# A hybrid attention layer on eight cores: value panel ahead of the memory panels, a new order of fillers in the stick-breaking sweep, and half of its copies on ScalarE

**Trace summary.** One profiled execution on the slowest core, in us unless ns is written; L12 is line 12 of the kernel. 1 busy time (PEld: TensorE's weight loads), 2 busy tenths in 40 slices (PEclk: granted clock), 3 DMA queues, 4 the chain that ended last, 5 costly groups with the idle time before them and its releaser, 6 DMA issues.

```text
span 263.6 us, 3384 instructions; the slowest of 8 cores (257.5 to 263.6 us)
## 1 busy us (share of the span) xinstructions
PE 241.8 (92%) x1371; PEld 206.4 (78%) x1371; DVE 167.3 (63%) x228; ACT 116.4 (44%) x153; POOL 2.9 (1%) x19
## 2 busy tenths in 40 slices
PE   7999999999599999996698979998999999997891
PEld 7777899999498877683586758898888888885780
DVE  1458638148937699496878889885736195107823
ACT  4557596144141499445162452414573431142322
POOL 4000000000000000000000000000000000000000
PEclk9998888998679999999589999998899999999999
DMA  6999981999025550252068000059940004091002
GB/s 176 320 311 341 336 269 27 318 309 316 4 68 184 228 119 0 45 196 119 0 190 286 4 1 2 0 162 230 311 175 2 0 0 159 6 277 37 0 2 81
DMA packets 10191, 36.99 MB, mean 140 GB/s; under 512 B 1216, under 2 KB 4288, under 8 KB 7616
## 3 DMA queue, kind: packets, MB, share of 16 engines
q1 hardware_dynamic: 9744, 36.48, 43.7%
q10 hardware_dynamic: 432, 0.29, 0.5%
HBM read 35.20 MB, written 0.52 MB: 136 GB/s over the span
## 4 chain that ended last, share of the span: by engine, by line
PE 40%; DVE 26%; DMA 15%; ACT 11%; issue 3%; SPq 3%; DVEq 0%; ACTq 0%
PE ps L496 27%; DMA m_raw<-in_mem_t 8%; DVE wlo L1177 6%; ACT whi L872 4%; DMA wraw<-in_w_in 3%; PE ps L843 3%; DVE keep L1328 3%; DMA nat<-in_mem 3%; SPq L377 2%; DMA nat<-in_x 2%; PE ps L790 2%; DVE beta L1334 1%; DVE nat L1149 1%; ACT mt L872 1%; ACT k_stack L872 1%
## 5 line engine op out<-in xcount | busy, mean ns | idle before, releaser
L496 PE MATMUL ps<-whi,ht 128*128 128x512 f32 (+1 forms) x224 | 49.1, 371 | 1.2 <-ACT whi L872 0.8
L1177 DVE TENSOR_TENSOR wlo<-wraw,whi 128x2048 fp32r<-128x2048 f32 x16 | 36.5, 2288 | 11.9 <-ACT whi L872 11.7
L496 PEld LDWEIGHTS ps<-whi,ht 128*128 128x128 f32 x224 | 38.0, 195 | 7.2 <-ACT whi L872 1.0
L872 ACT ACTIVATE whi<-wraw 128x2048 fp32r<-128x2048 f32 (+1 forms) x24 | 33.5, 1409 | 10.0 <-DMA wraw<-in_w_in 4.1
L496 PE MATMUL ps<-ht,whi 128*128 128x512 f32 x128 | 32.3, 399 | 0.0
L496 PEld LDWEIGHTS ps<-ht,whi 128*128 128x128 f32 x128 | 23.2, 188 | 5.3 <-issue 0.8
L496 PE MATMUL ps<-wlo,ht 128*128 128x512 f32 (+1 forms) x112 | 26.9, 387 | 0.0
L496 PEld LDWEIGHTS ps<-wlo,ht 128*128 128x128 f32 x112 | 20.5, 206 | 3.5
L496 PE MATMUL ps<-vhi,ht 128*128 128x264 f32 x128 | 19.1, 309 | 0.0
L549 PE MATMUL ps<-ht,whi 128*128 128x512 f32 x64 | 18.6, 423 | 0.3
L496 PEld LDWEIGHTS ps<-vhi,ht 128*128 128x128 f32 x128 | 18.4, 216 | 0.0
(11 more groups left out here) (259 smaller groups left out, 373.6 us busy)
## 6 DMA issues: line engine op xcount, KB each, us to landing
wraw<-in_w_in SPq DMA_DIRECT2D x14, 1024.0 KB, 7.8
nat<-in_x SPq DMA_DIRECT2D x4, 1024.0 KB, 10.0
x_raw<-in_x_t SPq DMA_DIRECT2D x7, 512.0 KB, 12.9
out_raw<-in_w_out SPq DMA_DIRECT2D x3, 1024.0 KB, 13.9
wraw<-in_w_mem_kv SPq DMA_DIRECT2D x2, 1024.0 KB, 20.1
m_raw<-in_mem_t SPq DMA_DIRECT2D x1, 1024.0 KB, 20.9
vraw<-in_w_in SPq DMA_DIRECT2D x1, 1024.0 KB, 24.7
nat<-in_mem SPq DMA_DIRECT2D x1, 1024.0 KB, 6.7
```

The source lines that it names most:

```text
L496: last = pe.matmul(dst, stat(i, k), move(j, k), start=(n == 0), stop=(n == 3 * KT - 1))
L872: return act.activation(dst, src, f, **kwargs)
L1177: dve.tensor_tensor(wlo[:, slot, :, :], wraw[:, slot, :, :], whi[:, slot, :, :].bitcast(F32), ALU.subtract).then_inc(w_lo, 1)
```

**Old kernel.**

| what | before |
|---|---|
| median time of 2 runs | 265.47 us |
| the profiled execution's own time | 265.27 us |
| its span (slowest core; all: 257.5 to 263.6) | 263.6 us |
| TensorE matmul busy | 241.8 us (92%) |
| VectorE busy | 167.3 us (63%) |
| ScalarE busy | 116.4 us (44%) |
| TensorE clock granted on that core, mean | 0.936 |
| DMA | 36.99 MB, mean 140 GB/s |

**Computes.**

```python
h = rmsnorm(x, g_pre)
u = h @ w_in                                   # 1024 x 4104
q_m, k_m, v_m, o_m, z_m, i_m, f_m, q_s, k_s, v_s, z_s, q_c, z_c = split(u)
# mLSTM: 4 heads x 128, causal conv(4) + SiLU on q and k, running maximum as stabiliser
q_m2, k_m2 = split(silu(causal_dwconv(concat(q_m, k_m))))
h_m = mlstm_chunkwise(q_m2, k_m2, v_m, i_m + i_bias, f_m + f_bias)
y_m = sigmoid(o_m) * head_rmsnorm(h_m, g_mlstm_head) * silu(z_m)
# stick-breaking: 4 heads x 64, strictly causal
z = q_s k_s^T * scale;  sp = softplus(z)
suffix = reverse_cumsum(-sp) + sp              # of the keys behind, up to the query
a = exp(z - sp + suffix);  h_s = a v_s
y_s = head_rmsnorm(h_s, g_sb_head) * silu(z_s)
# memory: 4 heads x 64, softmax over 256 tokens
k_c, v_c = split(rmsnorm(mem, g_mem) @ w_mem_kv)
h_c = softmax(q_c k_c^T * scale) v_c
y_c = head_rmsnorm(h_c, g_mem_head) * silu(z_c)
out = x + rmsnorm(concat(y_m, y_s, y_c) @ w_out, g_post)
```

**Change tried.** The value panel and the rows of x in natural layout are loaded ahead of the memory panels, and the value groups are computed before the memory's. The factors of the tokens (8 tiles) and of the memory (2 tiles) are computed and spread apart. The memory products stand between the steps of the gate chain. Panels change their slots, and z_s, z_c are loaded behind the low parts of three heads. The scores of the sweep take the low part of the queries over all 128 rows (head and copy) instead of 64. The sweep has another order of fillers, with half_tile(1, 1) behind the first scores. The first half of the turned share of each head leaves bank 6 by ScalarE, the second half by VectorE as before. ScalarE takes up the high parts and the gates' exponentials at other places.

```diff
 SLOTS = 4
-SLOT_OF = {"k_s": 0, "mem_k": 1, "mem_v": 2, "v_s": 3, "q_s": 0, "q_c": 1, "k_m0": 2, "q_m0": 3, "z_s": 0, "z_c": 1,
-           "q_m1": 2, "k_m1": 3, "v_m0": 0, "v_m1": 1, "o_m0": 2, "o_m1": 3, "z_m0": 2, "z_m1": 3, "out3": 0}
+SLOT_OF = {"k_s": 0, "v_s": 3, "mem_k": 1, "mem_v": 0, "q_s": 2, "q_c": 3, "k_m0": 1, "q_m0": 0, "z_s": 2, "z_c": 3,
+           "q_m1": 1, "k_m1": 0, "v_m0": 2, "v_m1": 3, "o_m0": 0, "o_m1": 1, "z_m0": 0, "z_m1": 1, "out3": 2}
 PANELS = list(SLOT_OF)
...
+BANK = {"k_s00": 0, "k_s01": 1, "k_s10": 2, "k_s11": 3}
+BANK |= {f"v_s{t}": (4 + t) % 6 for t in range(NT)}
+BANK |= {"mem_k0": 0, "mem_k1": 1, "mem_v0": 2, "mem_v1": 3}
 BANK |= {"q_sc": 2, "k_m00": 0, "k_m01": 1, "k_m10": 2, "k_m11": 3, "q_m0": 0, "q_m1": 1, "z_sc": 2, "q_m2": 3,
...
                 x_piece(i)
+            panel("v_s")
+            sp.dma_start(gw_raw[:, :, :], w_gate).then_inc(s_gw, 16)
+
+            def natural(i):
+                t0, t1 = NATURAL[i]
+                sp.dma_start(nat[NATURAL_IN[i]][:, :, :], mem3 if t0 == NT else x3[:, t0:t1, :]
+                             ).then_inc(s_nat[NATURAL_IN[i]], 16)
+
+            for i in range(4):
+                if i >= 2:
+
+                    sp.wait_ge(sq_act, i - 1)
+                    sp.wait_ge(sq_dve, i - 1)
+                natural(i)
             panel("mem_k")
             sp.dma_start(m_raw[:, :, :], mem_t).then_inc(s_mt, 16)
+            sp.dma_start(gate_par[:, :], gate_in).then_inc(s_gate, 16)
             panel("mem_v")
-            panel("v_s")
-            sp.dma_start(gw_raw[:, :, :], w_gate).then_inc(s_gw, 16)
-
-            for i, (t0, t1) in enumerate(NATURAL):
-                if i >= 2:
-
-                    sp.wait_ge(sq_act, i - 1)
-                    sp.wait_ge(sq_dve, i - 1)
-                sp.dma_start(nat[i % 2][:, :, :], mem3 if t0 == NT else x3[:, t0:t1, :]).then_inc(s_nat[i % 2], 16)
-            sp.dma_start(gate_par[:, :], gate_in).then_inc(s_gate, 16)
+
+            sp.wait_ge(bc_done, 1)
+            natural(4)
             def low_keys(h):
...
-            for name in PANELS[4:PANEL_NO["q_m1"]]:
+            for name in PANELS[4:PANEL_NO["z_s"]]:
                 panel(name)
-            for h in range(H):
+            for h in range(H - 1):
                 low_keys(h)
+            panel("z_s")
+            panel("z_c")
+            low_keys(H - 1)
             for name in PANELS[PANEL_NO["q_m1"]:PANEL_NO["z_m0"]]:
                 panel(name)
...
+            wait_high("v_s")
+            pe.wait_ge(gw_hi, 1)
+            pe.wait_ge(gw_lo, 1)
+
+            def spread_factors(tiles, b):
+
+                for first in range(tiles.start, tiles.stop, 4):
+                    some = slice(first, min(first + 4, tiles.stop))
+                    for part in range(2):
+                        last = pe.matmul(bank(b + (first - tiles.start) // 4, P * (some.stop - first)), ones_r[:, :],
+                                         diag[part][:, some, :], start=(part == 0), stop=(part == 1))
+                last.then_inc(bc_done, 1)
+
+            for t in range(NT):
+                tokens(f"v_s{t}", "v_s", t)
+                if t == 5:
+                    pe.wait_ge(diag_ready, 2)
+                    spread_factors(slice(0, NT), 6)
+
             for k in range(KT):
                 pe.wait_ge(lo_done, len(KEY_PIECES) + k + 1)
                 for n in range(2):
...
             pe.wait_ge(lf_ready, 1)
+            pe.wait_ge(bc_ready, 1)
             pe.matmul(bank(7, OWN * H, H), tri[:, 0, :], lf[:, 0:OWN, :], start=True, stop=False, skip_group_check=True)
             pe.matmul(bank(7, OWN * H), ones[:, :], lf_behind[:, :, :], start=False, stop=False, skip_group_check=True)
             pe.matmul(bank(7, H, NT * H), tri[:, 1, :], lf[:, OWN, :], start=False, stop=True, skip_group_check=True
                       ).then_inc(sums_done, 1)
-            tokens_pair("q_sc", "q_s", OWN, LOW)
-
-            def half_tile(a, half, first=0, end=3 * KT):
-                features(f"k_m{a}{half}", f"k_m{a // 2}", a % 2, slice(HALF * half, HALF * half + HALF), first, end)
-
-
-            half_tile(0, 0, 0, KT)
+            for n in range(2):
+                features(f"mem_k{n}", "mem_k", n, slice(0, NM), LOW, src=mtp)
...
-            half_tile(0, 0, KT, LOW)
-
+            tokens("mem_v0", "mem_v", 0, LOW)
+            tokens("mem_v1", "mem_v", 1)
+
+            pe.wait_ge(diag_ready, 4)
+            pe.wait_ge(bank_free[4], 2)
+            spread_factors(slice(NT, NT + 2), 4)
             pe.wait_ge(mrow_ready, 1)
...
+            tokens_pair("q_sc", "q_s", OWN)
+
+            def half_tile(a, half, first=0, end=3 * KT):
+                features(f"k_m{a}{half}", f"k_m{a // 2}", a % 2, slice(HALF * half, HALF * half + HALF), first, end)
...
                     pe.matmul(bank(4 + n), q_hi[:, h, :], k[:, keys], start=True, stop=False)
-                    pe.matmul(bank(4 + n), head_part(qs_lo, h)[:, h, :], head_part(k, h)[:, keys], start=False,
-                              stop=(n == 0))
+                    pe.matmul(bank(4 + n), qs_lo[:, h, :], k[:, keys], start=False, stop=(n == 0))
...
             sb_scores(0)
+            half_tile(1, 1)
+
+            sb_turn(0, 0)
+            sb_scores(1)
+            sb_turn(0, 1)
             own_queries(0)
             own_queries(1)
             part_of("z_sc", "z_s", 0)
-            sb_turn(0, 0)
-            sb_scores(1)
-            part_of("z_sc", "z_s", 1)
-            sb_turn(0, 1)
-            part_of("z_sc", "z_s", 2)
-            own_queries(2)
-
             sb_turn(1, 0)
             sb_scores(2)
-            own_queries(3)
             sb_turn(1, 1)
-            key_part(2, 0, 0)
+            part_of("z_sc", "z_s", 1)
+            part_of("z_sc", "z_s", 2)
             sb_values(0)
-            key_part(2, 0, 1)
+            own_queries(2)
             sb_turn(2, 0)
             sb_scores(3)
+            sb_turn(2, 1)
+            own_queries(3)
+            key_part(2, 0, 0)
+            key_part(2, 0, 1)
+
+            sb_turn(3, 0)
             key_part(2, 0, 2)
-            sb_turn(2, 1)
+            sb_turn(3, 1)
             key_part(2, 1, 0)
-            key_part(2, 1, 1)
-
-            sb_turn(3, 0)
-            key_part(2, 1, 2)
-            sb_turn(3, 1)
-            key_part(3, 0, 0)
             sb_values(1)
             for part in (1, 2):
-                key_part(3, 0, part)
+                key_part(2, 1, part)
             turn_sums()
+            half_tile(3, 0)
             half_tile(3, 1)
...
+            def sb_turned(h):
+
+                act.wait_ge(t_done, 2 * h + 1)
...
+                func(shares[h % 2][:, 0:HALF], bank(6), ACT.Copy).then_inc(t_copied, 1)
...
             own_rs = rsx[:, OWN:OWN + 1]
-            conv_sigmoid(0)
             sb_keep(0)
             sb_beta(0)
+            conv_sigmoid(0)
+            high("z_c")
+            sb_turned(0)
+            sb_keep(1)
+            sb_beta(1)
+            high("q_m1")
             conv_first(1)
             conv_first(2)
             conv_first(3)
-            high("q_m1")
-            sb_keep(1)
-            sb_beta(1)
+            sb_turned(1)
+            sb_keep(2)
+            sb_beta(2)
             act.wait_ge(pj_done, G["z_sc"] + 1)
             func(gates[:, HALF:D], bank(BANK["z_sc"]), ACT.Sigmoid, scale=own_rs).then_inc(zsc_sig, 1)
             high("k_m1")
             conv_sigmoid(2)
             conv_sigmoid(3)
-            sb_keep(2)
             conv_first(4)
-            sb_beta(2)
+            sb_turned(2)
+            sb_keep(3)
+            sb_beta(3)
             conv_first(5)
             conv_sigmoid(4)
             conv_sigmoid(5)
-            sb_keep(3)
-            sb_beta(3)
             high("v_m0")
+            sb_turned(3)
             high("v_m1")
+            conv_sigmoid(1)
...
             high("o_m0")
             conv_sigmoid(6)
+            high("o_m1")
             conv_first(7)
-            high("o_m1")
             conv_sigmoid(7)
...
+            dve.wait_ge(factors_ready, 1)
+            diagonals(slice(0, NT))
+            for t in range(4):
+                values_out(t)
             low("mem_k")
+            values_out(4)
             for k in range(KT):
...
+            values_out(5)
+            dve.wait_ge(ks_copied, 4)
+            dve.wait_ge(bc_ready, 1)
+            dve.tensor_tensor(k_s[:, :, :], k_s[:, :, :], rs_bc[:, :].unsqueeze(1).broadcast_to([P, 2, S]), ALU.mult
+                              ).then_inc(ks_scaled, 1)
+            values_out(6)
             low("mem_v")
...
             low("q_m0")
-            conv_scale(0)
             dve.wait_ge(mem_scores_done, 1)
             chain(dve.tensor_reduce(mx[:, :], ps[:, 4 * HALF:6 * HALF].rearrange("p (h m) -> p h m", h=H), AX_X,
                                     ALU.max))
             dve.tensor_scalar(nmx[:, :], mx[:, :], -(DA ** -0.5), None, ALU.mult).then_inc(mx_ready, 1)
```

(148 more changed lines are left out.)

58 lines of the change are left out of this document (26 added, 32 removed).

**Forecast.** TensorE, busy 92% of the span, was taken to set the time, through its waits and the clock it then gets. 265.5 - 5.5 - 3.5 + 2 = 258.5 us, range 252 to 265.

**After the run.** New time over old: 1.0343, so slower.

The changed kernel took 274.4 us (median of 11 runs, 272.85 to 276.56) against 265.31 us for the kernel before (median of 10). The ratio is 1.0343, with an interval of 1.0299 to 1.0388: slower by 3.4%, or 9.1 us. In some runs of the experiments the clock granted to TensorE was 0.81 from about 80 to 230 us on some or all cores, which makes them some per cent longer; the times of `e1`, `e3` and `e4` come from such runs, so for these their stages, and the spans of the cores that kept their clock, are read instead.

A forecast was written before the change was run, and what follows sets the result against it.

The forecast's parts named there:

- Step one: Value groups, factor spreading: earlier loads and a gate chain filled with memory products take back nearly all of 5.8 us, 5.5 us.
- Step two: Sweep, turned share: filler ahead of the first turn and four of eight copies on ScalarE gain about 3.5 of 4.9 us.
- Step three: Output gate: panel o_m0 loads only after k_m31, with only the own values group between; a charge of 2 us.
- The way to the other side: Late output-gate panels stop TensorE about 5 us, lower clock costs 3, sweep gains nothing: 267 us; slower by over 2%, chance 0.06.
- The clock falls with each wait: TensorE's clock drops around both bad waits, costing 2.8 us at the factor spreading and 2.0 us at the first turned share.
- The full score rows add no columns: Sweep scores: taking the queries' low part over all rows adds no columns; no term in the sum.

The follow-up runs named there:

- e1: The changed kernel with only the slots of the two output-gate panels, o_m0 and o_m1, exchanged; 278.4 us, at a mean clock of 0.85 to 0.86.
- e3: The changed kernel with ScalarE's share copies and next head's sigmoids put ahead of the convolution's operations in the sweep; 279.12 us, four cores at low clock.
- e4: The changed kernel with all copies of the share back on VectorE, each first half ahead of the next head's scan; 284.34 us, all cores at low clock.

**Why the prediction was wrong.**

The prediction was 258.5 us, from 265.5 less 5.5 for the value groups, less 3.5 for the sweep, plus 2 for the output gate's panel. The kernel took 274.4 us.

**The main cause.** The change moved the waits of TensorE rather than removing them. It put results that TensorE needs soon behind other work, or behind instructions that wait themselves: the gates on VectorE, the copies and sigmoids on ScalarE, the output gate's first panel on the DMA queue. TensorE's idle time, a span less its busy time, rose from 23.0 to 31.0 us (median of the cores). Four edits of order and slots, which keep the early values, the split factors, the full score rows and the copies by ScalarE, take the time from 274.4 to 261.05 us, 1.75% under the kernel before (the interval is 0.6% to 3.0%). Of these 13.3 us, the panel's slot is worth 4.7 us (265.74 us with only it left unmended) and the order on ScalarE in the sweep 4.4 us (265.48 us with only it left unmended). The stretches concerned grow by 5.4 and 5.1 us; the 261.05 us rests on four runs, so neither size is sure to the microsecond. The other two edits, both ahead of the sweep, go with the 4.7 us that the stretch to the first scores lost; they were not each left out in turn. Gates first alone took some 3 us off the time (two runs); the longer filler alone took off nothing that can be shown, as the sweep behind it grew by 2.9 us.

TensorE's busy time on the eight cores did not grow with the change (234 to 242 us before, 233 to 242 after). With the four edits TensorE still stands idle for 24.9 us, 1.9 more than before the change. So that kernel is not faster by fewer waits, as the prediction had it, but by less busy time: 231.2 against 236.1 us as the median of cores 0 to 3, at a mean clock of 0.98 against 0.97. An estimated 2.7 us of it is the gain from the full score rows, told below.

**Step one, "nearly all of the first, 5.5 us" from the value groups: failed.** That the factors would be ready by the sixth value group was right; the 3.0 us wait there is gone. But the step looked only at that wait, and not at what the moved work does to VectorE's queue up to the gates. VectorE's timeline in the changed kernel (start, us, line, operation, operands, count), and further down the same queue in the sweep, with TensorE's wait for the first of these behind them:

```profile
59.26 2.29 DVE L1265 TENSOR_TENSOR k_s<-k_s,rs_bc 128x2048 f32<-128x2048 f32 x1 [0.22 <-DVE v_s L1247]
...
62.23 2.29 DVE L1211 TENSOR_TENSOR wlo<-wraw,whi 128x2048 fp32r<-128x2048 f32 x1
64.44 0.22 DVE L1246 TENSOR_SCALAR gt<-ps,rsx 128x8 f32<-128x8 f32 x1
...
66.82 0.41 DVE L1291 TENSOR_TENSOR_SCAN cols<-ones,lf 128x7 f32<-128x7 f32 x4
...
126.01 2.29 DVE L1211 TENSOR_TENSOR wlo<-wraw,whi 128x2048 fp32r<-128x2048 f32 x1
...
129.73 0.30 DVE L1342 TENSOR_TENSOR q_in<-q_in,rs_bc 128x132 f32<-128x132 f32 x1
```

```profile
67.29 0.63 PE L615 MATMUL ps<-lf,tri 128*128 128x28 f32 x2 [3.20 <-DVE cols L1291]
```

The scaling of the keys and the low part of mem_v (the memory's value panel), 4.6 us, stand ahead of the eighth value group's gates at 64.44, although TensorE had begun the memory products at 59.89. The filler of 32 products lasted 4.2 us. TensorE then waited 3.2 us on this core and 2.8 to 5.5 on the others, and got 0.50 of the clock from 68 to 72 us. Later the shortened filler, 16 products where there had been 24, uncovered 2.0 us of ScalarE's exponentials on every core, with a clock of 0.58 behind it on this one. With the same work counted, this stretch lost 3.6 us instead of gaining 5.5. With the gates taken first, the running sums came 3.5 us earlier.

**Step two, "about 3.5 us" from the sweep: failed.** It lost 1.4 us. The old wait of 2.9 us, for VectorE's first copy of the first head, did go. But I had priced ScalarE's copy by its own time, as load taken off VectorE, and had expected later waits of one or two microseconds. They were 3.4 and 4.2 us, at the second and third head, and were waits for that very copy. ScalarE's timeline at the second head shows why, with TensorE's wait under it:

```profile
125.15 1.23 ACT L888 ACTIVATE k_m<-conv_in,pt 128x1024 f32<-128x1024 f32 x1
129.19 0.49 ACT L888 ACTIVATE q_m<-q_in,pt 128x128 f32<-128x128 f32 x1 [2.82 <-DVE q_in L1342]
130.06 0.49 ACT L888 ACTIVATE q_m<-q_in,pt 128x128 f32<-128x128 f32 x1 [0.38 <-DVE q_in L1342]
130.46 0.57 ACT L888 ACTIVATE share_odd<-ps 128x512 f32<-128x512 f32 x1
130.94 1.01 ACT L888 ACTIVATE keep<-ps 128x1024 f32<-128x1024 f32 x1
```

```profile
131.18 1.06 PE L707 MATMUL ps<-ident,beta 128*128 128x128 f32 x4 [3.37 <-ACT share_odd L888]
```

ScalarE stood idle for 2.8 us, waiting for a small scaling of the convolution that VectorE had behind a 2.3 us low part (126.01 to 129.73 in the rows before). The copy, whose transposes TensorE had issued at 126.15, was next in line, and the next head's sigmoid behind it. The Trainium skill, page "PSUM — Partial Sum Buffer", section "Engine vs sequencer instructions", says that the queues of ScalarE and VectorE "are strict FIFO"; the rows agree, as the copy stands behind the two convolution operations ahead of it and starts at 130.46, 0.4 us after the second of them started. The copies on ScalarE are not themselves the loss: with all copies back on VectorE the sweep took 58.35 us, against 55.9 us for the changed sweep at the same low clock. With copy and sigmoids ahead of the convolution's operations it took 49.8 to 51.2 us on the four cores that kept their clock, in place of 55.15.

**Step three, "I charge 2 us" for o_m0: mechanism right, size too small.** The charge was for the output gate's first panel, which now loads late. Both panels wait for k_m31, the last half tile of the mLSTM's keys; TensorE has only the own values group to do, and it waited 3.0 us for the high part and 1.6 us for the low part. That stretch lost 3.0 us against the kernel before. With the rest mended and only the slots as the change has them it lost 5.4 us (23.5 in place of 18.1). The term left out that the low part, 2.3 us more, comes after the high part. On some cores it left out the clock too: with the rest mended, the slowest core had 3.7 us of wait and 1.7 us of half clock there. In the changed kernel itself the clock fell behind that wait on one core of eight. The way to the other side that I named, a stop of about 5 us there, was nearly its true size (4.6 us on the slowest core), but I gave it 267 us in all and slower by over 2% a chance of 0.06; the time went past it, as the first two steps lost as well.

**"The clock falls with each wait": not so.** In the changed kernel the waits of 2.0, 3.0 and 3.4 us left the clock at 1.00 on some cores and not on others; the numbers are in the last section.

**"The full score rows add no columns": right, but a gain was missed.** The change gives the score products of the queries' low part 128 rows in place of 64. The number of columns is the same, yet each head's scores took 0.67 us less, as shown below.

**What to carry to other kernels.**

Before a filler or a producer is moved, read each engine's queue as a line: for every result that TensorE will wait for, add up what stands ahead of it there, with the waits of those instructions too, and not only its own duration. A reordering that takes away one wait is worth nothing until it is known which result TensorE asks for next and whether that one is on time; a wait can also cost some two microseconds more at the half clock behind it (1.7 us behind one of 3.7 us), or nothing. When two panels are loaded one behind the other, the one needed first belongs in the slot that comes free first.

**What the runs showed of the hardware.**

**Rows of unlike height cost time between products.** Before, each head's scores alternated between products over 128 and over 64 rows; after, all have 128. TensorE's timeline before, first head:

```profile
110.74 0.40 PE L679 MATMUL ps<-k_stack,q_hi 128*128 128x512 f32 x1
111.07 0.50 PE L680 MATMUL ps<-k_stack,qs_lo 64*128 64x512 f32 x1
111.50 0.50 PE L679 MATMUL ps<-k_stack,q_hi 128*128 128x512 f32 x1
...
112.35 0.23 PE L682 MATMUL ps<-maskb,identb 128*128 128x128 bf16 x1
```

and after:

```profile
111.75 0.40 PE L697 MATMUL ps<-k_stack,q_hi 128*128 128x512 f32 x1
111.99 0.40 PE L698 MATMUL ps<-k_stack,qs_lo 128*128 128x512 f32 x1
112.22 0.40 PE L697 MATMUL ps<-k_stack,q_hi 128*128 128x512 f32 x1
...
112.69 0.23 PE L699 MATMUL ps<-maskb,identb 128*128 128x128 bf16 x1
```

From the first score product to the mask it takes 1.61 us before and 0.94 us after, 0.67 us less, though the sum of rows is larger. For the second head it is 1.69 and 1.02 us, again 0.67 us less; the clock was 1.00 for both kernels at the first head. An estimate from this head for all four is 2.7 us, hidden in the sweep's net loss. The Trainium skill, page "TensorEngine Tiling (Array Packing)", section "Key Properties", says that a change of tiling mode drains TensorE. The trace agrees as far as the steps go, 0.33 to 0.43 us where the heights differ and 0.23 us where they are the same; no run tried this part alone.

**The same wait does not always cost clock.** In the changed kernel all eight cores wait 3.4 us for the copy of the second head. In the four microseconds behind that wait the clock was 0.57 to 0.62 on five cores and 1.00 on the other three (0, 1 and 6). Behind the wait of 4.2 us at the third head it was 0.50 on all eight. Behind waits of 2.9, 3.0 and 3.1 us for the output gate's high part it was 1.00 on cores 0, 7 and 5, and behind one of 3.4 us it was 0.65 on core 2. What tells them apart was not tried.

**A lower clock without waits.** In several runs the granted clock lay at 0.81 over stretches in which TensorE hardly waited (0.81 from 180 to 202 us with 22.00 us busy, in the kernel with the slots exchanged), on all cores or on some: in one execution of the kernel with the new order on ScalarE, cores 2 to 5 had a mean clock of 0.86 to 0.87 and the other four 0.945 to 0.973. The kernel before had 276.5 and 276.8 us, each with some cores at a clock of 0.82 to 0.87, where its runs without such cores took 262.5 to 266.1 us. What sets it was not tried.
